# Splitting the per-head retention loop into stages and putting off the output transposes to the next head

## The diff under test

Five things. In each head the transposes of k (L500 to L508) move behind the v and g projection. The loop over the tiles is cut into stages: all scores, then all state products with the copies of S and its updates, then the outputs tile by tile. For that the buffers of masked scores, normed output and bf16 state have one part per tile. The transposes of the normed output and the copies into MT are put in a list and recorded in the next head, behind its transposes of k; those of the last head follow the loop. To make room, the scratch output of the squares shares the buffer `hbuf`. Switches for debugging that are off are also dropped.

```diff
-        junk = sb("junk", [128, D], BF16)
+        hbuf = sb("hbuf", [128, D], BF16)
+        junk = hbuf
...
-        sTm = sb("sTm", [128, 2, 128], BF16); rr = sb("rr", [128, 2, 256], BF16)
-        Sbf = sb("Sbf", [128, 2, 256], BF16)
+        sTm = sb("sTm", [128, 3, 128], BF16); rr = sb("rr", [128, 3, 256], BF16)
+        Sbf = sb("Sbf", [128, 3, 2, 256], BF16)
...
+            deferred = []
             for h in range(4):
...
-                for tl in range(ntl):
-                    pa, pr = nextps()
-                    pv = pa.bitcast(BF16)
-
-                    def trk(e, tl=tl, pv=pv):
...
                 for tl, (kind, ti) in enumerate(tiles):
                     smp = (ti == 8 and kind == "m")
                     pa, pr = nextps()
...
+                for tl in range(ntl):
+                    pa, pr = nextps()
+                    pv = pa.bitcast(BF16)
+
+                    def trk(e, tl=tl, pv=pv):
...
+                for fn in deferred:
+                    fn()
+                deferred = []
+                if not prefix:
+                    for tl, (kind, ti) in enumerate(tiles):
...
                         P.op(PE, mms, reads=[R["kT"], R["qT"]], writes=[rpS])
...
+                for tl, (kind, ti) in enumerate(tiles):
+                    smp = (ti == 8 and kind == "m")
+                    if smp:
+                        continue
+                    pP, rpP = nextps()
...
+                    P.op(PE, mmP, reads=[R["ktok"], R["vd"]], writes=[rpP])
+                    if not prefix:
+                        P.op(ACT, lambda e, h=h, tl=tl: e.activation(out=Sbf[:, tl], in_=S[:, h], func=AF.Copy), reads=[rS], writes=[R[f"Sbf{tl}"]])
+                    P.op(DVE, lambda e, pP=pP, h=h: e.scalar_tensor_tensor(
+                        out=S[:, h].rearrange("p c e -> p (c e)"), in0=S[:, h].rearrange("p c e -> p (c e)"),
+                        scalar=float(gam[h] ** 128), in1=pP, op0=ALU.mult, op1=ALU.add),
+                        reads=[rpP, rS], writes=[rS])
...
+                for tl, (kind, ti) in enumerate(tiles):
...
+                    P.op(PE, mmoi, reads=[R[f"sTm{tl}"], R["vt"]], writes=[rpO])
...
+                    rs, r_rs = rmsnorm_stats(oB[:, i2, :], R[f"oB{i2}"], 256)
...
+                    def stage4(tl=tl, h=h, tsl=tsl):
                         pa, pr = nextps()
                         pv = pa.bitcast(BF16)
...
+                        P.op(PE, trr, reads=[R[f"rr{tl}"], R["ident"]], writes=[pr])
...
+                    deferred.append(stage4)
+            for fn in deferred:
+                fn()
+            deferred = []
```

More of the change, by code:

```diff
@@ L255, in build_nc @@
         P = Prog(nc)
+        build_nc.sbuf_left = nc.sbuf_bytes_remaining
         R = {}
@@ L262, in build_nc @@
         for n in ["ident", "bc4", "S0", "S1", "S2", "S3", "psc", "wpool", "mask", "dec", "rowmask",
-                  "junk", "uprev", "Sbf", "qT", "kT", "ktok", "vt", "vd", "Gp"]:
+                  "hbuf", "uprev", "Sbf", "qT", "kT", "ktok", "vt", "vd", "Gp"]:
             res(n)
         for i in range(2):
-            res(f"oA{i}"); res(f"oB{i}"); res(f"sTm{i}"); res(f"rr{i}")
+            res(f"oA{i}"); res(f"oB{i}")
+        for i in range(3):
+            res(f"sTm{i}"); res(f"rr{i}"); res(f"Sbf{i}")
         for i in range(8):
@@ L314, in rmsnorm_stats @@
             P.op(ACT, lambda e: e.activation(out=junk[:, 0:n], in_=src_ap, func=AF.Square, accum_out=ss),
-                 reads=[src_res], writes=[R["junk"], r_ss])
+                 reads=[src_res], writes=[R["hbuf"], r_ss])
             sq, r_sq = nextstat()
@@ L338, in transpose_to @@
                     reads=[pr], writes=[dst_res])
-        hbuf = sb("hbuf", [128, D], BF16)
-        res("hbuf")
         state = {"arena_parents": [], "hm_parents": [], "x_parents": []}
@@ L475, in do_block @@
                 sB, r_wB = load_w(srcs)
-                for qk in ([1] if (prefix or DBG.get("noq")) else [0, 1]):
+                for qk in ([1] if prefix else [0, 1]):
                     dstT, r_dst = (qT, R["qT"]) if qk == 0 else (kT, R["kT"])
@@ L523, in do_block @@
                          reads=[pr, R["dec"]], writes=[R["vd"]])
[L524 to L531, removed]
+                    if not prefix:
+                        P.op(ACT, lambda e, pa=pa, tl=tl: e.activation(out=vt[:, tl, :], in_=pa[:, 0:256], func=AF.Copy), reads=[pr], writes=[R["vt"]])
+                        P.op(ACT, lambda e, pa=pa, tl=tl: e.activation(out=Gp[:, tl, :], in_=pa[:, 256:512], func=AF.Silu), reads=[pr], writes=[R["Gp"]])
@@ L532, in do_block @@
                         P.op(DVE, lambda e, tl=tl, h=h: e.tensor_tensor(out=Gp[:, tl, :], in0=Gp[:, tl, :], in1=wn[:, h * 256:(h + 1) * 256], op=ALU.mult),
                              reads=[R["Gp"], r_wn], writes=[R["Gp"]])
[L534 to L540, removed]
+                for tl in range(ntl):
+                    pa, pr = nextps()
+                    pv = pa.bitcast(BF16)
+                    def trk(e, tl=tl, pv=pv):
+                        e.transpose(out=pv[:, 0:128], in_=kT[:, 0, tl * 128:(tl + 1) * 128], identity=ident[:])
+                        return e.transpose(out=pv[:, 128:256], in_=kT[:, 1, tl * 128:(tl + 1) * 128], identity=ident[:])
+                    P.op(PE, trk, reads=[R["kT"], R["ident"]], writes=[pr])
+                    P.op(ACT, lambda e, tl=tl, pv=pv: e.activation(out=ktok[:, tl, :], in_=pv[:, 0:256], func=AF.Copy), reads=[pr], writes=[R["ktok"]])
@@ L541, in do_block @@
+                for fn in deferred:
[4 more added lines that the diff above has]
+                        smp = (ti == 8 and kind == "m")
+                        tsl = slice(tl * 128, (tl + 1) * 128)
                         pS, rpS = nextps()
@@ L547, in do_block @@
                         mk = mask[:, 1 if smp else 0, h, :]
-                        P.op(DVE, lambda e, pS=pS, mk=mk, i2=i2: e.tensor_tensor(out=sTm[:, i2, :], in0=pS[:, 0:128], in1=mk, op=ALU.mult),
-                             reads=[rpS, R["mask"]], writes=[R[f"sTm{i2}"]])
-                    if not smp:
[L551 to L599, removed]
-                            return e.matmul(pO[:, 0:256], lhsT=sTm[:, i2, :], rhs=vt[:, tl, :], start=True, stop=True)
-                        P.op(PE, mmoi, reads=[R[f"sTm{i2}"], R["vt"]], writes=[rpO])
-                        P.op(ACT, lambda e, pO=pO, i2=i2: e.activation(out=oA[:, i2, :], in_=pO[:, 0:256], func=AF.Copy), reads=[rpO], writes=[R[f"oA{i2}"]])
-                        qd = dec[:, (4 if smp else 0) + h:(4 if smp else 0) + h + 1]
-                        P.op(DVE, lambda e, pO=pO, i2=i2, qd=qd: e.scalar_tensor_tensor(
-                            out=oB[:, i2, :], in0=pO[:, 256:512], scalar=qd, in1=oA[:, i2, :], op0=ALU.mult, op1=ALU.add),
-                            reads=[rpO, R[f"oA{i2}"], R["dec"]], writes=[R[f"oB{i2}"]])
-                        rs, r_rs = rmsnorm_stats(oB[:, i2, :], R[f"oB{i2}"], 256)
-                        P.op(DVE, lambda e, i2=i2, rs=rs, tl=tl: e.scalar_tensor_tensor(
-                            out=rr[:, i2, :], in0=oB[:, i2, :], scalar=rs, in1=Gp[:, tl, :], op0=ALU.mult, op1=ALU.mult),
-                            reads=[R[f"oB{i2}"], r_rs, R["Gp"]], writes=[R[f"rr{i2}"]])
@@ new lines, in do_block, with mmP @@
+                        P.op(DVE, lambda e, pS=pS, mk=mk, tl=tl: e.tensor_tensor(out=sTm[:, tl, :], in0=pS[:, 0:128], in1=mk, op=ALU.mult),
+                             reads=[rpS, R["mask"]], writes=[R[f"sTm{tl}"]])
+                for tl, (kind, ti) in enumerate(tiles):
+                    smp = (ti == 8 and kind == "m")
+                    if smp:
+                        continue
+                    pP, rpP = nextps()
+                    def mmP(e, pP=pP, tl=tl):
+                        e.matmul(pP[:, 0:256], lhsT=ktok[:, tl, 0:128], rhs=vd[:, tl, :], start=True, stop=True)
+                        return e.matmul(pP[:, 256:512], lhsT=ktok[:, tl, 128:256], rhs=vd[:, tl, :], start=True, stop=True)
+                    P.op(PE, mmP, reads=[R["ktok"], R["vd"]], writes=[rpP])
+                    if not prefix:
+                        P.op(ACT, lambda e, h=h, tl=tl: e.activation(out=Sbf[:, tl], in_=S[:, h], func=AF.Copy), reads=[rS], writes=[R[f"Sbf{tl}"]])
[3 more added lines that the diff above has]
+                        reads=[rpP, rS], writes=[rS])
+                    if (kind, ti) == ("m", 7):
+                        dma(SP, nrp[h].rearrange("(c p) e -> p c e", p=128), S[:, h], reads=[rS])
@@ new lines, in do_block, with mmoc, mmsc, mmsu @@
+                if prefix:
+                    continue
+                for tl, (kind, ti) in enumerate(tiles):
+                    smp = (ti == 8 and kind == "m")
+                    tsl = slice(tl * 128, (tl + 1) * 128)
+                    i2 = tl % 2
+                    pO, rpO = (psum[:, 7, :], R["ps7"]) if smp else nextps()
+                    if not smp:
```

(65 more changed lines are left out.)

## What the kernel has to compute

```python
def retention_chunk(S, qkv, log_gamma):
    q, k, v = qkv
...
    scores = jnp.einsum('bhid,bhjd->bhij', q, k) * decay[None]
    o_inner = jnp.einsum('bhij,bhje->bhie', scores, v)
...
    o_cross = jnp.einsum('bhid,bhde->bhie', q, S) * q_dec[None, :, :, None]
...
    S_new = jnp.exp(C * log_gamma)[None, :, None, None] * S + jnp.einsum(
        'bhjd,bhje->bhde', k * k_dec[None, :, :, None], v)
    return S_new, o_inner + o_cross
```

## Baseline

| what | value |
|---|---|
| median of 3 runs | 3266.17 us |
| profiled execution: time, span | 3278.0 us, 3276.5 us |
| TensorE matmul busy | 62% of the span |
| VectorE, ScalarE busy | 17%, 15% |
| GpSimd's DMA queue, as a share of 16 engines | 71.3% |
| chain that ended last | TensorE 47%, DMA 31%, VectorE 8%, ScalarE 7%, issue 5% |
| granted TensorE clock, mean of the core | 0.796 of full speed |

### Its profile

One profiled execution on the slowest core, in us unless ns is written; L12 is line 12 of the kernel. 1 busy time (PEld: TensorE's weight loads), 2 busy tenths in 40 slices (PEclk: granted clock), 3 DMA queues, 4 the chain that ended last, 5 costly groups with the idle time before them and its releaser, 6 DMA issues.

```text
span 3276.5 us, 28087 instructions; the slowest of 8 cores (3231.6 to 3276.5 us)
## 1 busy us (share of the span) xinstructions
PE 2018.4 (62%) x10476; PEld 1095.6 (33%) x10476; DVE 561.6 (17%) x863; ACT 497.5 (15%) x955; POOL 221.5 (7%) x199
## 2 busy tenths in 40 slices
PE   0665565745567782765567677834455574767786
PEld 0444332323334331432234343312222232434432
DVE  1332223120000002133200000020234312000001
ACT  1111222230000002222210000021122222000001
POOL 0101000000000000000000000000000000000000
PEclk9877787868778896877778778966766686888898
DMA  7979978758886999566666878993678684787697
GB/s 167 126 104 166 135 92 97 94 70 110 117 124 109 137 157 185 79 90 103 103 96 110 130 127 123 155 196 55 103 163 173 158 190 67 120 128 129 111 157 130
DMA packets 443309, 408.25 MB, mean 125 GB/s; under 512 B 8266, under 2 KB 435786, under 8 KB 438952
## 3 DMA queue, kind: packets, MB, share of 16 engines
q0 software_dynamic: 395312, 325.60, 71.3%
q1 hardware_dynamic: 47864, 80.87, 7.9%
HBM read 703.71 MB, written 28.31 MB: 223 GB/s over the span
## 4 chain that ended last, share of the span: by engine, by line
PE 47%; DMA 31%; DVE 8%; ACT 7%; issue 5%; SPq 1%; DVEq 0%; ACTq 0%; POOLq 0%
DMA WB<-w_up 14%; PE psum L693 10%; PE psum L686 8%; DMA WB<-w_down 7%; PE psum L517 6%; PE psum L487 6%; PE psum L711 6%; PE psum L647 4%; ACT junk L314 3%; PE psum L389 2%; DMA WB<-w_in 2%; DMA nrs<-X 2%; ACT HM L336 2%; DMA ACTA<-c_poolA 1%; SPq L288 1%
## 5 line engine op out<-in xcount | busy, mean ns | idle before, releaser
L693 PE MATMUL psum<-HM,WB 128*128 128x384 bf16 x2112 | 430.7, 365 | 346.9 <-DMA WB<-w_up 346.9
L711 PE MATMUL psum<-WB,ACTA 128*128 128x512 bf16 x1584 | 370.5, 398 | 66.3 <-DMA WB<-w_down 64.3
L693 PEld LDWEIGHTS psum<-HM,WB 128*128 128x128 bf16 x2112 | 224.3, 107 | 532.7 <-issue 425.0
L686 PE MATMUL psum<-HM,WB 128*128 128x384 bf16 x2112 | 373.1, 331 | 5.2 <-ACT HM L336 5.2
L332 PE MATMUL psum<-ident,hbuf 128*128 128x128 bf16 x416 | 48.5, 309 | 363.4 <-DVE hbuf L367 236.1
L686 PEld LDWEIGHTS psum<-HM,WB 128*128 128x128 bf16 x2112 | 209.9, 100 | 150.4 <-issue 18.1
L711 PEld LDWEIGHTS psum<-WB,ACTA 128*128 128x128 bf16 x1584 | 159.8, 102 | 276.3 <-issue 109.2
L517 PE MATMUL psum<-WB,HM 128*128 128x512 bf16 (+1 forms) x1088 | 220.2, 372 | 1.7 <-DMA WB<-w_in 1.7
L487 PE MATMUL psum<-HM,WB 128*128 128x384 bf16 (+1 forms) x1152 | 211.3, 350 | 12.6 <-DMA WB<-w_in 9.1
L288 POOL DMA_DIRECT2D WB<-w_in x80 | 91.8, 1148 | 1132.5 <-PE psum L487 420.4
L332 PEld LDWEIGHTS psum<-ident,hbuf 128*128 128x128 bf16 x416 | 42.3, 143 | 370.5 <-issue 370.5
(11 more groups left out here) (107 smaller groups left out, 1661.4 us busy)
## 6 DMA issues: line engine op xcount, KB each, us to landing
WB<-w_in POOLq DMA_DIRECT2D x72, 1024.0 KB, 11.4
WB<-w_gate POOLq DMA_DIRECT2D x33, 2048.0 KB, 23.1
WB<-w_up POOLq DMA_DIRECT2D x33, 2048.0 KB, 15.2
WB<-w_down POOLq DMA_DIRECT2D x24, 2048.0 KB, 23.8
WB<-w_out POOLq DMA_DIRECT2D x12, 2048.0 KB, 17.3
WB<-w_down POOLq DMA_DIRECT2D x12, 1536.0 KB, 25.8
WB<-w_in POOLq DMA_DIRECT2D x8, 2048.0 KB, 27.9
X<-sret SPq DMA_DIRECT2D x64, 256.0 KB
```

The lines of the kernel that those rows point to most:

```text
L686: ins = e.matmul(pg[:, 0:nt], lhsT=WB[:, s, k, fc * 128:(fc + 1) * 128], rhs=HT[:, k, 0:nt], start=(k == 0), stop=(k == 15))
L693: ins = e.matmul(pu[:, 0:nt], lhsT=WB[:, s, k, fc * 128:(fc + 1) * 128], rhs=HT[:, k, 0:nt], start=(k == 0), stop=(k == 15))
L711: ins = e.matmul(pbs[tl][0], lhsT=actT[:, k0 + kk, tl * 128:(tl + 1) * 128], rhs=WB[:, s, kk, :], start=(k0 + kk == 0), stop=(k0 + kk == N ...
```

## A guess before measuring

TensorE's order was taken to bound the main heads: 85 us from two prompt blocks plus about 27 from decode heads, some 112, less 12 for DMA, giving 3166 us, range 3128 to 3205.

## Measured

New time over old: 0.9492, so faster.

The changed kernel took 3109.3 us (median of 10 runs, 3097.87 to 3187.11); the ratio to the kernel before is 0.9492, 95% interval 0.946 to 0.9524. The ratio leaves out disturbed runs, of which the medians hold some, so it isn't their quotient. Of 3266 us it is a gain of 166 us. The profiled span went from 3276.5 to 3113.2 us, 163.3 us less, on core 1, which is the slowest in both profiles.

A forecast was written before the change was run, and what follows sets the result against it.

The forecast's parts named there:

- the waits that it expected to go: TensorE's waits in main heads: 3.5 us for rotated k, then 4.2, 3.0 and 3.0 us for the normed output.
- the limit that it saw in the DMA: Weight loads: prefix block 2's 121 GB/s at DMA share 0.92; no prefix gain, prompt heads nearer 35 to 36 us.
- the prefix: Prefix blocks: no gain expected, as block 2 already moved 121 GB/s with the DMA engines at 0.92.
- the heads of the two prompt blocks: Two prompt blocks' heads: 2 x 42 = 85 us saved, before the deduction for DMA.
- less 12 for the DMA: Deduction of 12 us for weight loads in prompt heads and each slot's second half waiting out the first, 13.7 us.
- the decode heads: Four decode heads of 81 us: only the k wait and last tile's transposes go, about 27 us saved.
- the fourth head of a prompt block: Last head of a prompt block: nothing to run beside its chains, gains some 5 us.
- The shared scratch buffer: Scratch of the squares: costs nothing, since ScalarE's order already puts each square behind the earlier tile's copies.
- The feared exposure of the output projection's weights: Output projection, three blocks: four loads each exposed some 13 us, about 150 us, kernel near 3305 us; slower: 0.03.
- the first three heads of a prompt block: Prompt blocks: 12.5 us saved per head, from the 3.5 us k wait and about 9 us behind v instead of 18.

The follow-up runs named there:

- the seven kernels: The kernel before (ratio 1), the whole change (0.9492) and five follow-up kernels that drop, undo or add single parts (0.9605 to 0.9929).

## Afterwards

### Why the prediction was wrong

The direction was right, and so were the waits that it expected to go. Wrong was the limit that it saw in the DMA; the clock was left out, and some sizes were too small. Forecast were 3166 us, 100 us less; measured was a ratio of 0.9492, 166 us less.

**The main cause** of the gain is TensorE's program order in the retention heads. It waited there for results of VectorE and ScalarE, and after the change it has matmuls of its own to do in that time. On core 1 the heads of the three main blocks took 131.0 of the 163.3 us less, the prefix 24.6, all the rest 7.7. The parts were isolated on the chip: the transposes of k moved alone gave 0.9824; the stages added to that 0.9706; and the putting off on top the full 0.9492. Stages and putting off need each other. On top of the moved transposes, in the heads of the two prompt blocks on core 1, stages alone took off 30.9 us, putting off alone 17.7 and both together 71.6. Without stages, TensorE's 41.4 us of waits for the normed output in main block 1 only become 38.8 us of waits for the state copy, whose update VectorE still has behind the norm chain.

**Where the forecast fell short**, on core 1: the prefix gave 24.6 us, forecast was nothing; the heads of the two prompt blocks gave 104.6, forecast were 85 less 12 for the DMA; the decode heads gave 26.4, forecast were 27; the rest gave 7.7, forecast was nothing.

**Right:** the fourth head of a prompt block gains little (6.0 us, forecast 5). The shared scratch buffer cost nothing visible: from the start of the output projection to the first gate matmul it was 94.1 us before and 92.8 after. The feared exposure of the output projection's weights didn't come, as the page of the kernel after shows in its costliest groups (last column: idle time before it):

```profile
L658 PE MATMUL psum<-WB,HM 128*128 128x512 bf16 x576 | 132.1, 394 | 2.4 <-ACT HM L632 2.4
```

**Right in part by luck:** the decode heads, forecast 27 us, gave 26.4 (323.3 to 296.9). 8.3 of these are v at a higher clock, which the sum didn't have, so the waits that it named gave less than it said. And two kernels with the same code there took 296.9 and 303.3 us.

**The step that failed: the DMA as a ceiling.** The prediction read 121 GB/s at a DMA share of 0.92 in prefix block 2 as the most that the weight loads can do. From this it expected nothing in the prefix, prompt heads of 35 to 36 us in place of 32, and took 12 us off (six such heads would have cost some 20). After the change the same prefix block moved 144 GB/s and the prompt heads up to 151, and those of block 1 took 28.1 to 31.3 us (the fourth 39.7). The kernel before had itself moved more, in its third prefix block, at a share above 1 (the last three numbers are granted clock, DMA share and GB/s):

```profile
253.00:372.60 119.60, 60.87 (x406) 43.14 (x407) 34.42 (x55) 24.58 (x42) 12.50 (x11) 0.72 1.18 166
```

The first two prefix blocks were held by the order of TensorE, and their loads waited for slots that TensorE freed late: in the kernel before TensorE waited 14.1 us in each for the rotated k and for no weight. Putting k's transposes back ahead of v in the prefix alone shows it: the prefix grew from 348.1 to 373.5 us on core 1, the 121 GB/s came back, and the ratio went from 0.9492 to 0.9605. The gain of 24.6 us is less exact than it looks, since kernels with the same order in the prefix took up to 357.2 us.

Loads do bind in places. In the third prefix block, with two tiles, TensorE waited 10.8 us for the heads' weights before the change and 17.4 us after it. In the first two blocks it came to 8.1 us after the change; the longest of these waits is that of v in the fourth head of prefix block 1, in the timeline of TensorE:

```profile
133.37 0.81 PE L511 MATMUL psum<-WB,HM 128*128 128x256 bf16 x6 [2.86 <-DMA WB<-w_in]
```

**A term that was left out: the clock.** The sum took v at its old durations. In the kernel before, v took 11.9 to 13.0 us in place of 10.4 in eight of the twelve main heads, behind a gap of 3.5 us. With that gap filled with matmuls that nobody uses, v took 10.4 us in all main heads and the kernel 0.7% less (ratio 0.9929, interval 0.9898 to 0.9961), about 23 us. In the whole change this is part of the gains above and does not come on top of them. Not all of the clock is won back: q and k of the second to fourth heads of main block 1 still take 12.1 to 12.5 us, where the first head's take 10.4.

**Terms that were too small:** for the first three heads of a prompt block the sum had 12.5 us each; measured on block 1 were 16.2, 17.3 and 13.8. The first head shows the pieces: 10.4 us behind v (17.8 to 7.4, forecast 9), 4.1 ahead of v (forecast 3.5, since the transposes of k left as well) and 1.7 of clock. The two prompt blocks gave 53.2 and 51.4 us, forecast were 42 each.

**What stays open:** 7.7 us on core 1 lie outside the prefix and the heads. The stretch from the output projection of block 1 to the pooling of block 2, which the seven kernels run in the same order, took between 656.9 and 695.1 us on this core over the profiles, so I read nothing into that part.

### What to carry to other kernels

An engine that takes its work in program order pays for each result that it waits for while other work of its own lies further down. Put that other work in between, and look for the second wait that appears once the first is gone: here the output transposes and the state update had to leave the norm chain together. Before a bandwidth in a profile is taken for a ceiling, see who the loads' issue waits for: if it is the consumer that frees the buffers, the rate is that of the consumer.

### What the runs showed of the hardware

A wait of 3.5 us in which TensorE did nothing was often followed by a fall of the granted clock: in eight of the twelve main heads v right behind it took 11.9 to 13.0 us, with a granted clock of 0.80 and 0.86 in two of them; in the other four, behind the same wait, it took the 10.4 us of the full clock. Filled with matmuls, the wait was followed by v in 10.4 us in every main head, at 1.00 in the two read off. The Trainium skill, "TensorE: Matmul & The Clock Gate", section "HAM oscillation — how this bites in real kernels", tells that a wait can throttle TensorE's clock again, so that the next work starts slow; eight of the twelve heads here agree, four do not.

There is also a slower clock without a gap. In the kernel with only k's transposes moved, core 1 took 6.30 us for v in the prefix, where it took 5.24 in the kernel after, with TensorE busy all the time; the row of the first v:

```profile
91.80:98.10 6.30, 6.30 (x52) 5.24 (x50) 3.67 (x7) 0.00 (x0) 1.15 (x1) 0.81 0.60 62
```

The granted clock is 0.81 through the stretch, neither of the two levels, and the k matmuls ahead of it took 6.30 in place of 5.21 us as well in the later heads. The Trainium skill, the same page, section "Seeing it yourself", describes a current limit that takes a whole die to 13/16 of the clock when three of its cores run dense matmuls. The figure of 0.81 agrees with that. The whole die was not seen to slow: in the same stretch, counted from each core's own start, core 0 stood at 0.81 too, cores 2 and 3 at 1.00. No run here shows what set it off.
